# A two-block transformer kernel: V copied out in three pieces, finer signals, branch weights ahead of the reloads, seven of eight merged tiles split ahead

### Which function is being tuned?

```python
hx = modulate_2(rms_norm_2(x, norm1), sh1, sc1)
ak, av, gk, gv, lrf, lrb, aq, gq, go, ga, gg = jnp.split(hx @ w_in, IN_OFFSETS, axis=-1)
...
attn_x = gqa_attention(qx, jnp.concatenate([kx, kc], axis=1), jnp.concatenate([vx, vc], axis=1))
...
ox_f, _ = gla_chunked(qgx, kgx, vgx, gfx, s_f)
ox_b, _ = gla_chunked(flip_t(qgx), flip_t(kgx), flip_t(vgx), flip_t(gbx), s_b)
gla_x = gla_output(ox_f + flip_t(ox_b), go, gla_norm)
y = sigmoid(ga) * (attn_x @ w_br_attn) + sigmoid(gg) * (gla_x @ w_br_gla)
x = x + gt1 * (y @ w_out)
x = x + gt2 * sq_relu_mlp(modulate_2(rms_norm_2(x, norm2), sh2, sc2), w_mlp1, w_mlp2)
```

### What was edited?

- V of a GLA head (three PSUM banks) is copied out by ScalarE in three pieces at three places of the round, each with a signal of its own; the first two places are before the second and third exponential of scores. The first transposes of decayed keys wait for two pieces, the state steps and the output gate's product for all three.
- `kq_made` now counts twice a head: after the keys and queries of the sequence, and after the keys of the context. The own scores and the first V products wait for the first count.
- The scores of a query tile wait for their own tile's queries and no longer for both tiles.
- VectorE takes the low part of the output gate's weights ahead of copying the attended values, where it came after.
- `out_products` issues its 16 state matmuls first and the 8 matmuls with V behind them, with the wait for the last level between.
- The fetch of `U_D + 2` is issued ahead of the wait for the last GLA store.
- The last step of the branch loop is written out: merged tiles 0 to 6 are split into high and low while TensorE computes the last branch tile, and `U_WO` is split between tiles 6 and 7.
- The reciprocal's signal `p_rr` is folded into `p_norm`, which frees a semaphore for `v_mm`.

```diff
@@ -527,9 +527,9 @@
...
             sp.dma_start(L_RAW[:, 0:6, :], O_HOME[:, 0:6, :]).then_inc(l_back, 16)
+            unit(at(U_D + 2))
             sp.wait_ge(o_stored, 16 * 2 * GH_)
             sp.dma_start(L_RAW[:, 6:8, :], O_HOME[:, 6:8, :]).then_inc(l_back, 16)
-            unit(at(U_D + 2))
             unit(at(U_D + 3))
...
@@ -858,15 +858,16 @@
             def kq_out(i):
...
                 nc.scalar.copy(KT[:, 0:T], BANK[0])
-                nc.scalar.activation(QT, BANK[1], ACT.Copy, scale=DK ** -0.5)
+                nc.scalar.activation(QT, BANK[1], ACT.Copy, scale=DK ** -0.5).then_inc(kq_made, 1)
                 act.wait_ge(pe_done, unit_kq(i) + 1)
...
-            def v_out(i):
-                act.wait_ge(pe_done, U_G + 4 * i + 3)
-                for n in range(3):
-                    last = nc.scalar.copy(V[:, 2 * n:2 * n + 2, :].rearrange("p a e -> p (a e)"), BANK[n])
-                last.then_inc(v_made, 1)
+            def v_out(i, n):
+                if n < 2:
+                    act.wait_ge(v_mm, 2 * i + n + 1)
+                else:
+                    act.wait_ge(pe_done, U_G + 4 * i + 3)
+                nc.scalar.copy(V[:, 2 * n:2 * n + 2, :].rearrange("p a e -> p (a e)"), BANK[n]).then_inc(v_made, 1)
             def out_gate(i, e):
...
@@ -922,16 +923,18 @@
...
                 copy_pt(i, 0)
+                v_out(i, 0)
                 exp_p(i, 1)
...
                 copy_pt(i, 1)
+                v_out(i, 1)
                 exp_p(i, 2)
...
                 level(i, 3)
-                v_out(i)
+                v_out(i, 2)
                 copy_pt(i, 3)
...
@@ -1017,15 +1020,21 @@
...
             split_hi(at(U_D + 4))
-            with act.Fori(0, KD - 2) as i:
-                u = At(U_D + 4, i, 2)
+            def gates_step(u):
                 split_hi(u + 1)
...
                 branch_gates(u, [BANK[0], BANK[1]], [SGB[0][:], SGB[1][:]])
-                split_hi(u + 2)
-            act.wait_ge(evac_done, U_WO)
+
+            with act.Fori(0, KD - 3) as i:
+                gates_step(At(U_D + 4, i, 2))
+                split_hi(At(U_D + 6, i, 2))
+            gates_step(at(U_D + 14))
             for k in range(KD):
+                if k == KD - 1:
+                    split_hi(at(U_WO))
+                    act.wait_ge(evac_done, U_WO)
                 nc.scalar.copy(H_HI[:, k, 0:T], Y[:, k, :]).then_inc(a_hi_made, 1)
+
             def wo_out(j):
...
@@ -1536,7 +1545,7 @@
...
             def decayed(i, d):
-                dve.wait_ge(kq_made, i + 1)
+                dve.wait_ge(kq_made, 2 * i + 2)
                 dve.wait_ge(eb_made, 2 * i + d + 1)
...
@@ -1646,8 +1655,8 @@
...
             def normalise(i, n):
                 dve.wait_ge(p_exp, 8 * i + n + 1)
-                nc.vector.reciprocal(STAT[:, 38 + n % 2:39 + n % 2], STAT[:, 36 + n % 2:37 + n % 2]).then_inc(p_rr, 1)
-                dve.wait_ge(p_rr, 8 * i + n + 1)
+                nc.vector.reciprocal(STAT[:, 38 + n % 2:39 + n % 2], STAT[:, 36 + n % 2:37 + n % 2]).then_inc(p_norm, 1)
+                dve.wait_ge(p_norm, 2 * (8 * i + n) + 1)
                 nc.vector.tensor_scalar(PP[n % 2][:], PP[n % 2][:], STAT[:, 38 + n % 2:39 + n % 2], None, ALU.mult).then_inc(p_norm, 1)
...
             def attended(i, p):
@@ -1672,8 +1681,8 @@
...
                 level_d(i, 2)
+                split_lo(at(U_G + 4 * i + 3))
                 attended(i, 0)
-                split_lo(at(U_G + 4 * i + 3))
...
@@ -1788,15 +1797,24 @@
...
             merge(at(U_D + 3), at(1), [Y[:, 6, :], Y[:, 7, :]], [BANK[2], BANK[3]])
-            with dve.Fori(0, KD - 2) as i:
+            with dve.Fori(0, KD - 3) as i:
                 u = At(U_D + 4, i, 2)
...
                 merge(u + 1, At(2, i, 1), [SGB[0][:], SGB[1][:]], [BANK[2], BANK[3]])
-            for k in range(KD):
+
+            def merged_lo(k):
                 dve.wait_ge(a_hi_made, 2 * KD + k + 1)
                 nc.vector.tensor_tensor(H_LO[:, k, 0:T], Y[:, k, :], H_HI[:, k, 0:T].bitcast(F32), ALU.subtract).then_inc(y_ready, 1)
+
+            split_lo(at(U_D + 15))
+            for k in range(KD - 1):
+                merged_lo(k)
+            dve.wait_ge(evac_done, U_D + 15)
+            split_lo(at(U_WO))
+            merge(at(U_D + 15), at(KD - 1), [SGB[0][:], SGB[1][:]], [BANK[2], BANK[3]])
+            merged_lo(KD - 1)
...
@@ -2186,7 +2204,7 @@
...
             def own_scores(i):
-                pe.wait_ge(kq_made, i + 1)
+                pe.wait_ge(kq_made, 2 * i + 1)
                 if i == 0:
...
@@ -2199,20 +2217,24 @@
             def gv(i, t):
...
                 if t == 0:
-                    pe.wait_ge(kq_made, i + 1)
+                    pe.wait_ge(kq_made, 2 * i + 1)
                     pe.wait_ge(lo_done, u.v + 1)
+                elif t == 4:
+                    pe.wait_ge(kq_made, 2 * i + 2)
                 hi = W_HI[u.slot][:].rearrange("p (k m) -> p k m", k=KD)
...
                     last = exact(dst, H_HI[:, k, t * P:(t + 1) * P], H_LO[:, k, t * P:(t + 1) * P], hi[:, k, :], lo[:, k, :], k == 0, k == KD - 1)
+                if t in (1, 3):
+                    last.then_inc(v_mm, 1)
                 if t == TA // P - 1:
...
             def kd_turns(i, d):
...
                 if d == 0:
-                    pe.wait_ge(v_made, i + 1)
+                    pe.wait_ge(v_made, 3 * i + 2)
                 else:
...
@@ -2221,6 +2243,7 @@
...
             def state_steps(i, d):
                 pe.wait_ge(kdt_made, 2 * i + d + 1)
+                pe.wait_ge(v_made, 3 * i + 3)
                 for n, c in enumerate((0, 1, 2) if d == 0 else (3, 2, 1)):
...
@@ -2257,15 +2280,19 @@
...
             def out_products(i):
                 pe.wait_ge(st_made, 8 * i + 8)
+                for e in range(2):
+                    ee = slice(e * P, (e + 1) * P)
+                    for c in range(NC_):
+                        cc = slice(c * CH, (c + 1) * CH)
+                        dst = BANK[e][:, cc]
+                        pe.matmul(dst, ST[0][:, c, ee], QB[0][:, cc], start=(c == 0), stop=False)
+                        pe.matmul(dst, ST[1][:, c, ee], QB[1][:, cc], start=False, stop=False)
                 pe.wait_ge(lv_cp, len(LEVELS) * (i + 1))
...
                         cc = slice(c * CH, (c + 1) * CH)
-                        dst = BANK[e][:, cc]
-                        pe.matmul(dst, V[:, c, ee], AM[:, cc], start=True, stop=False)
-                        pe.matmul(dst, ST[0][:, c, ee], QB[0][:, cc], start=False, stop=False)
-                        last = pe.matmul(dst, ST[1][:, c, ee], QB[1][:, cc], start=False, stop=True)
+                        last = pe.matmul(BANK[e][:, cc], V[:, c, ee], AM[:, cc], start=False, stop=(c == NC_ - 1))
                 last.then_inc(o_mm, 1)
...
             def out_squares(i):
@@ -2281,7 +2308,7 @@
...
             def scores(i, n):
                 m, c = n // 4, n % 4
-                pe.wait_ge(q_made, 2 * i + 2)
+                pe.wait_ge(q_made, 2 * i + m + 1)
                 if n > 0:
...
@@ -2291,7 +2318,7 @@
...
             def turn(i, n):
-                pe.wait_ge(p_norm, 8 * i + n + 1)
+                pe.wait_ge(p_norm, 2 * (8 * i + n) + 2)
                 if n == 0:
...
```

More of the change, by code:

```diff
@@ L391, in build @@
          q_sin, q_made, k_ready, q_sum, q_hi_made, sc_made, mx_made, nb_made, p_exp,
-         p_rr, p_norm, p_t, pt_made, pv_made, at_made, a_hi_made, a_ready, y_a, y_g,
+         v_mm, p_norm, p_t, pt_made, pv_made, at_made, a_hi_made, a_ready, y_a, y_g,
          y_ready, relu_made, m_hi_made, m_ready) = (
@@ L401, in build @@
             q_sin q_made k_ready q_sum q_hi_made sc_made mx_made nb_made p_exp
-            p_rr p_norm p_t pt_made pv_made at_made a_hi_made a_ready y_a y_g
+            v_mm p_norm p_t pt_made pv_made at_made a_hi_made a_ready y_a y_g
             y_ready relu_made m_hi_made m_ready
```

### What does the profiler show before the change?

The page is one execution under the profiler, slowest core; times in us unless marked ns, Lnnn a source line. Parts: engine busy times, 40 slices in busy tenths (PEclk is TensorE's granted clock), DMA queues, the critical chain, the costliest instruction groups (busy, mean ns, idle before and its releaser), DMA issues.

```text
span 2793.4 us, 33207 instructions
## 1 busy us (share of the span) xinstructions
PE 2720.6 (97%) x12906; PEld 2280.9 (82%) x12906; DVE 1576.5 (56%) x2135; ACT 853.8 (31%) x957; POOL 75.6 (3%) x150
## 2 busy tenths in 40 slices
PE   6999999999999999999999999999999999999999
PEld 5888878888888888888888887888888788778887
DVE  5735648635576367655763455577677532564433
ACT  3222134212242122422411333345545512332211
POOL 0100000000000000000000000000000000000000
PEclk9999999999999999999999999999999999999999
DMA  7634523635536345332363322212112433232232
GB/s 282 238 130 168 198 94 102 235 107 186 177 105 245 119 169 199 102 104 92 135 224 104 133 98 103 65 43 66 60 45 65 151 106 105 76 101 96 90 104 77
DMA packets 94662, 356.14 MB, mean 127 GB/s; under 512 B 10976, under 2 KB 12000, under 8 KB 85728
## 3 DMA queue, kind: packets, MB, share of 16 engines
q1 hardware_dynamic: 74848, 252.74, 27.1%
q0 software_dynamic: 19280, 101.23, 10.0%
q10 hardware_dynamic: 432, 0.75, 0.1%
HBM read 344.19 MB, written 8.39 MB: 126 GB/s over the span
## 4 chain that ended last, share of the span: by engine, by line
PE 91%; DVE 4%; ACT 2%; DMA 1%; issue 1%; SPq 0%; DVEq 0%; ACTq 0%
PE ps L1883 23%; PE ps L1885 23%; PE ps L1884 23%; PE ps L2068 4%; PE ps L2070 4%; PE ps L2069 4%; PE ps L2306 1%; DMA w_raw<-in_units 1%; PE ps L2255 1%; DVE h_lo L1209 0%; PE ps L2300 0%; DVE w_raw_lo L1073 0%; PE ps L1903 0%; PE ps L1905 0%; DVE w_lo L1073 0%
## 5 line engine op out<-in xcount | busy, mean ns | idle before, releaser
L1883 PE MATMUL ps<-h_hi,w_hi 128*128 128x512 f32 x1936 | 756.1, 391 | 9.0 <-DVE h_lo L1209 4.0
L1885 PE MATMUL ps<-h_hi,w_lo 128*128 128x512 f32 x1936 | 754.7, 390 | 0.0
L1884 PE MATMUL ps<-h_lo,w_hi 128*128 128x512 f32 x1936 | 754.7, 390 | 0.0
L600 ACT CAST w_hi<-w_raw 128x2048 fp32r<-128x2048 f32 (+1 forms) x240 | 422.5, 1760 | 620.9 <-PE ps L1885 519.9
L1073 DVE TENSOR_TENSOR w_lo<-w_raw,w_hi 128x2048 fp32r<-128x2048 f32 (+1 forms) x219 | 458.4, 2093 | 134.3 <-ACT w_hi L600 134.1
L1883 PEld LDWEIGHTS ps<-h_hi,w_hi 128*128 128x128 f32 x1936 | 364.4, 188 | 88.1 <-issue 11.0
L1885 PEld LDWEIGHTS ps<-h_hi,w_lo 128*128 128x128 f32 x1936 | 364.3, 188 | 76.4
L1884 PEld LDWEIGHTS ps<-h_lo,w_hi 128*128 128x128 f32 x1936 | 364.4, 188 | 75.1
L1883 PE MATMUL ps<-g_hi,w_hi 128*128 128x512 f32 x960 | 373.5, 389 | 0.0
L1884 PE MATMUL ps<-g_lo,w_hi 128*128 128x512 f32 x960 | 373.4, 389 | 0.0
L1885 PE MATMUL ps<-g_hi,w_lo 128*128 128x512 f32 x960 | 373.4, 389 | 0.0
(11 more groups left out here) (332 smaller groups left out, 2912.3 us busy)
## 6 DMA issues: line engine op xcount, KB each, us to landing
w_raw<-in_units SPq DMA_DIRECT2D x350, 512.0 KB, 4.5
ada<-in_ada_t POOLq DMA_DIRECT2D x56, 1024.0 KB, 6.6
w_raw<-in_units SPq DMA_DIRECT2D x128, 352.0 KB, 3.6
ada<-in_ada_t POOLq DMA_DIRECT2D x64, 512.0 KB, 5.0
ada_first<-in_ada_t SPq DMA_DIRECT2D x8, 1024.0 KB, 17.8
x_res<-in_x SPq DMA_DIRECT2D x4, 512.0 KB, 7.7
x_home<-x_res POOLq DMA_DIRECT2D x1, 2048.0 KB, 6.5
attn_tq<-attn_qx SPq DMA_DIRECT2D x32, 64.0 KB, 2.0
```

Of the source, the lines that this page charges most:

```text
L600: nc.scalar.copy(W_HI[u.slot][:, 0:n], W_RAW[u.slot][:, 0:n]).then_inc(hi_done, 1)
L1883: pe.matmul(dst, hi[:, k, c], rhs_hi(k), start=(k == 0), stop=False)
L1884: pe.matmul(dst, hi[:, k, c], rhs_lo(k), start=False, stop=False)
L1885: last = pe.matmul(dst, lo[:, k, c], rhs_hi(k), start=False, stop=(k == kt - 1))
```

### How fast was the old version?

| what | value |
|---|---|
| time, median of three runs | 2794.59 us (2793.25 to 2794.68) |
| profiled execution, own time | 2795.09 us |
| span of the profiled execution | 2793.4 us, 33207 instructions |
| TensorE busy (PE) | 2720.6 us, 97% of the span |
| VectorE busy (DVE) | 1576.5 us, 56% |
| ScalarE busy (ACT) | 853.8 us, 31% |
| mean granted TensorE clock | 0.991 of full speed |
| DMA | 356.14 MB, mean 127 GB/s |
| chain that ended last, by engine | PE 91%, DVE 4%, ACT 2%, DMA 1%, issue 1% |

### What was predicted before the run?

TensorE, busy for 97% of the span, was taken to bound the kernel. Waits of 18.4 us plus 3.5 us of clock, near 22 us, less 1 us for moved waits, gave 2773.5 us, range 2767.5 to 2780.5 us.

### Did it help?

The kernel now needs 1.0% less time.

The changed kernel takes 2767.17 us (median of four runs, 2765.97 to 2767.74) against 2793.92 us beside it: a ratio of 0.9898, with a 95% interval of 0.9887 to 0.9910. It is faster by 26.75 us.

A forecast was written before the change was run, and what follows sets the result against it.

The forecast's parts named there:

- transposes of decayed keys: In four heads they wait 7.1 us for V's copies; early pieces and the earlier weight split were to free 6.5 us.
- keys' signal: The key signal was to free 1.2 us of its 1.4 us wait.
- waits that move to the softmax chain: 1 us taken off the gain for waits moving there, since VectorE is busy through most of a round.
- first head's scores: They stop waiting for the second query tile, 3.5 us; the next VectorE step gives back about one: 2.5 us gained.
- late fetch before the branches: 5.1 us wait from U_D + 2 issued behind a store; issuing about 3 us earlier, with less beside it, gains 4.5 us.
- merged tiles: Splitting seven merged tiles under the last branch products was to remove a wait of 3.7 us.
- clock behind long waits: Clock 0.50 in 2231 to 2235 us and 0.58 in 2390 to 2394 us costs 2.0 and 1.7 us; 3.5 us regained.
- aims at five of these waits: TensorE's waits at the decayed-key transposes, before the branches, merged tiles, first head's scores and key signal; together 18.4 us.
- the strongest way to the other side: V copies ahead of exponentials and U_WO's split behind seven casts lengthen chains TensorE waits for; time ends near 2801 us.

### Why the time fell by more than was forecast

**The main cause.** The change took away waits of TensorE, as was forecast, and the largest part came from two edits in the heads together: VectorE takes the output gate's weights ahead of the attended values, and ScalarE copies V out in pieces. With both put back the kernel took 2780.1 us instead of 2767.2, 12.9 us of the 26.75 us (2793.9 to 2767.2). With the weights' fetch put back alone it took 2772.4 us (5.2), with the merged tiles' early split put back 2772.2 us (5.1), with the scores' signal put back 2770.6 us (3.5). These four add up to 26.6 us. The times were taken beside different runs of the kernel before and carry intervals of about 4.6 us to either side, so the sum's closeness is partly luck: taken each against the kernel before of its own batch, they add up to 23.8 us. In the profiles, the time from the first head's own scores to the last matmul fell by 29.8 us (996.3 to 966.5), and the same four edits put back gave 13.0, 5.5, 5.9 and 3.5 us of it, 27.9 us. The keys' signal and the order of the output products were not tried alone; they and a wait that is new, of the scores for an exponential, have what is left, about 2 us.

**Term by term.** The measured column follows the starts of the same matmuls through both traces, so a wait counts with all the delay that it made; the clock's entry is what is left of the 29.8 us. Followed in the same way, the slow clock cost 1.5 us in the first head, 2.7 us before the branches and 1.7 us at the merged tiles, 5.9 us.

| term | forecast, us | measured, us |
|---|---|---|
| transposes of decayed keys, four heads | 6.5 | 7.5 |
| third level's wait for VectorE, four heads | not counted | 5.1 |
| keys' signal, three heads | 1.2 | 2.2 |
| state products ahead of the V products, four heads | not counted | 2.3 |
| waits that move to the softmax chain, three heads | -1.0 | -2.2 |
| first head's scores, less their new wait for an exponential | 2.5 | 1.7 |
| late fetch before the branches | 4.5 | 3.6 |
| merged tiles | 3.7 | 3.9 |
| clock behind long waits | 3.5 | 5.7 |
| sum | 20.9 | 29.8 |

**The step that failed** is the list of what can be gained. The forecast said that the change "aims at five of these waits" and left two waits out. VectorE's new order was counted only as help for the transposes. But in the kernel before, TensorE also waited 1.0 us a head at the third level (L2255) for that same VectorE, 4.0 us in all, and 0.3 to 0.4 us a head at the output products (L2266) for the last level's scores. Both are in its list of waits (total us, times, longest us):

```profile
PE ps L2255 <- DVE gla_el L1584: 4.0, 4, 1.0
...
PE ps L2266 <- DVE gla_a L1590: 1.4, 4, 0.4
```

With the order alone put back the level's wait returned at exactly that size, and the four heads took 6.0 us longer, while the transposes stayed free. With the V copies alone put back the transposes waited 1.6 us a head again, where they had waited 1.8, so the new order does little for them. So each of the two edits had a wait of its own: the forecast counted 6.5 us for both, and 12.9 us were measured. The wait at the output products is gone in the changed kernel, where the products with the state come first; that edit was not tried alone. The two left-out terms are 7.4 us of the 8.9 us by which the table's sums differ.

**The second step that failed** is taking a wait at its recorded size. The second head of the changed kernel is 3.71 us shorter (104.29 to 100.58 us), but its idle time is only 2.96 us less (3.61 to 0.65). The start of the matmul after a recorded wait of 1.006 us moved by 1.163 us, and the next one moved by another 0.100 us; for waits of 0.360 and 0.462 us the delays were 0.60 and 0.72 us, for one of 1.782 us it was 1.88 us in all. Most of it is that the recorded end of a matmul of 256 columns lies 0.28 us after its start, while in the stream the next starts after 0.12 us: a wait is counted only from that end, although the engine could have begun 0.16 us before. The Trainium skill's page "TensorE: Matmul & The Clock Gate", under "Step-by-step: what each phase is for", says that the drain of one matmul overlaps the filling of the next; by that a wait also costs the overlap, and the trace agrees as to the direction, with 0.16 us a wait. The Trainium skill's page "Perfetto Trace Analysis", under "Tensor Engine Instruction (MATMUL, LD_WEIGHTS)", says that the recorded end of a matmul is an estimate, which fits waits that are recorded too short.

**The clock** was the right mechanism and too small a term. The forecast took the losses from two windows, 0.50 in 2231 to 2235 us and 0.58 in 2390 to 2394 us, behind the waits before the branches and at the merged tiles. In the kernel before the clock was also 0.83 in 2235 to 2239 us, and 0.50 at a place that no term named, behind the first head's wait of 3.5 us:

```profile
1820.00:1823.40 3.40, 3.40 (x15) 3.11 (x15) 1.43 (x3) 0.27 (x1) 0.00 (x0) 0.50 0.00 0
```

That alone is 1.7 us. The changed kernel has 1.00 at the same work in all of these places. That the waits cause it was shown by putting them back: with the 3.7 us wait ahead of the output products the clock was 0.50 over 3.4 us behind it, with the 3.5 us wait in the first head 0.53 over 3.6 us, with 5.7 us before the branches 0.62 over 4 us. The Trainium skill's page "TensorE: Matmul & The Clock Gate", under "What's actually happening", says that the slow level is the default and that activity releases it; these runs agree, with 0.50 behind the waits and 1.00 where they are gone.

**The fetch** of the branches' first weights was overrated by a quarter, 4.5 us against 3.6. It was to start 3 us sooner and to land faster, having less beside it. The rows are SyncE's issues and the cast that waits for them, in the changed kernel.

```profile
2198.20 0.83 SPq L462 DMA_DIRECT2D w_raw<-in_units  x2
2205.51 0.33 SPq L532 DMA_DIRECT2D l_raw<-gla_home  x1
```

```profile
2206.29 1.91 ACT L600 CAST w_hi<-w_raw 128x2048 fp32r<-128x2048 f32 x1 [5.66 <-DMA w_raw<-in_units]
```

From issue to cast are 8.1 us, against 8.7 us before, when the issue came at 2217.68 and the cast at 2226.37 us. Counted from the end of TensorE's work ahead of the wait, the issue came 3.0 us sooner, as forecast. The landing got only 0.6 us faster; while the fetch ran, the DMA engines were busy for a mean share of 0.65, against 0.57 before, so they were not freer than before. The last reload's issue then came 7.3 us behind the fetch's, but TensorE did not wait for it. A wait of 1.6 us stayed.

**What held:** the direction, the 3.7 us of the merged tiles to 0.2 us, and that the strongest way to the other side, the V copies ahead of the exponentials lengthening the chain that TensorE waits for, would not come. TensorE's new wait at the scores, 1.2 us in the first head and about 0.6 us in each of the others, was the same 3.0 us with the copies put back behind the exponentials. In the first head it went when the scores' signal was put back; what brings it in the others was not tried alone.

### What carries over to other kernels?

List every wait of the bounding engine in the stretch, shortest ones too, and ask of each edit which of them it touches: an order moved on a helper engine can feed two waits at once. In this kernel a wait in the dense matmul stream cost its recorded length plus 0.1 to 0.25 us, so price it above what the list says, and look at the granted clock behind each wait before summing what is to be gained. Work that two engines can both do early, like copying finished tiles, belongs into a helper's idle time ahead of the chain that the bounding engine waits for.

### What did the runs show of the hardware that was not expected?

Every wait of 3.5 us or more in the heads, before the branches and at the merged tiles, in the kernel before and in three experiments, had a clock of 0.50 behind it, over 3.4 us or, once, 6.8 us. Shorter waits mostly had none: 1.6 us in the changed kernel left 1.00. But they are not safe. In the first head TensorE waits 1.3 us and then runs a row of one-column matmuls, and behind them the clock is low in every kernel of this document, over 6.8 us in all but one. The changed kernel still has it, at a cost of 3.4 us:

```profile
1807.72:1814.55 6.83, 6.83 (x34) 6.83 (x34) 4.51 (x9) 1.96 (x3) 0.00 (x0) 0.50 0.32 77
```

With VectorE's order put back, the clock was low behind a wait of 1.8 us before the branches:

```profile
2217.80:2222.00 4.20, 4.20 (x12) 3.29 (x13) 4.20 (x8) 4.20 (x10) 0.00 (x0) 0.59 0.99 357
```

With VectorE's order and the V copies both put back, it was low behind a wait of 1.9 us in the first head, and not behind one of 1.9 us before the branches:

```profile
1819.70:1823.10 3.40, 3.40 (x19) 3.40 (x18) 3.26 (x7) 0.32 (x1) 0.00 (x0) 0.50 0.00 0
2224.00:2228.00 4.00, 3.93 (x17) 3.29 (x18) 4.00 (x7) 4.00 (x9) 0.00 (x0) 1.00 1.01 381
```

Two more waits of 1.9 us before the branches, with the merged tiles and with the scores' signal put back, had 1.00 behind them. So of the five waits of 1.8 to 1.9 us in the first head and before the branches, two were followed by the slow clock; of the eight of 1.8 us at the transposes, in the kernel before and with order and copies both put back, none was. What decides it stays open. It makes a difference of 1.7 us from one profile to the next, which may be part of why single runs of one kernel differ by up to 4.3 us.
